# Two of eight tiles of a depthwise convolution on GpSimd instead of VectorE

**Profiler page.** How to read it: one execution, slowest core, us unless ns; L and a number is a source line. 1 busy time by engine, 2 the same in 40 slices (tenths; PEclk the granted TensorE clock), 3 DMA queues, 4 the chain that set the end, 5 groups by cost and what they waited for, 6 DMA issues and landing times.

```text
span 1843.0 us, 33216 instructions
## 1 busy us (share of the span) xinstructions
PE 1744.8 (95%) x12232; PEld 1599.7 (87%) x12232; DVE 1252.0 (68%) x2120; ACT 880.3 (48%) x1411; POOL 74.3 (4%) x119
## 2 busy tenths in 40 slices
PE   6999999999999999999989999999799999899998
PEld 5899998888999889998778999899677788879997
DVE  6877778568777877766556555599985564455554
ACT  2444466544444434445665444536255654554443
POOL 2000012100000100000000000100000000000000
PEclk9999999999999999999999999999899999999999
DMA  9898857657888698854336655444432155336562
GB/s 354 306 302 290 293 132 206 131 203 259 304 292 294 164 339 287 288 169 138 115 93 162 191 185 180 136 139 151 131 86 69 46 183 183 115 102 204 179 188 68
DMA packets 123657, 352.78 MB, mean 191 GB/s; under 512 B 9850, under 2 KB 52874, under 8 KB 114224
## 3 DMA queue, kind: packets, MB, share of 16 engines
q1 hardware_dynamic: 108128, 262.18, 44.9%
q10 hardware_dynamic: 12432, 78.65, 12.6%
q0 software_dynamic: 3008, 10.74, 1.8%
HBM read 347.31 MB, written 4.22 MB: 191 GB/s over the span
## 4 chain that ended last, share of the span: by engine, by line
PE 72%; DVE 14%; ACT 6%; issue 5%; DMA 2%; POOL 0%; ACTq 0%; DVEq 0%; POOLq 0%
PE ps L779 61%; DVE w_lo L189 4%; DVE arena L2655 3%; ACT w_hi L183 2%; DMA arena<-in_mod_w 2%; PE ps L354 2%; PE ps L2962 1%; DVE arena L344 1%; PE ps L3044 1%; DVE resid L1193 1%; PE ps L647 1%; PE ps L390 1%; DMA arena<-in_small 1%; PE ps L377 1%; PE ps L3022 1%
## 5 line engine op out<-in xcount | busy, mean ns | idle before, releaser
L779 PE MATMUL ps<-t_hi,w_hi 128*128 128x256 f32 (+1 forms) x2616 | 750.1, 287 | 13.5 <-DVE t_lo L708 6.1
L779 PE MATMUL ps<-t_lo,w_hi 128*128 128x256 f32 (+1 forms) x2616 | 742.0, 284 | 0.0
L779 PE MATMUL ps<-t_hi,w_lo 128*128 128x256 f32 (+1 forms) x2616 | 741.8, 284 | 0.0
L779 PEld LDWEIGHTS ps<-t_hi,w_hi 128*128 128x128 f32 (+1 forms) x2616 | 501.5, 192 | 31.0 <-issue 16.0
L779 PEld LDWEIGHTS ps<-t_lo,w_hi 128*128 128x128 f32 (+1 forms) x2616 | 501.6, 192 | 2.1
L779 PEld LDWEIGHTS ps<-t_hi,w_lo 128*128 128x128 f32 (+1 forms) x2616 | 501.6, 192 | 0.2
L1054 DVE TENSOR_TENSOR w_lo<-raw,w_hi 128x1024 fp32r<-128x1024 f32 x258 | 313.6, 1224 | 156.9 <-ACT w_hi L1043 156.9
L189 DVE TENSOR_TENSOR w_lo<-raw,w_hi 128x1024 fp32r<-128x1024 f32 x240 | 289.0, 1221 | 159.2 <-ACT w_hi L183 159.1
L1043 ACT ACTIVATE w_hi<-raw 128x1024 fp32r<-128x1024 f32 x258 | 269.1, 1053 | 175.0 <-PE ps L779 172.5
L183 ACT ACTIVATE w_hi<-raw 128x1024 fp32r<-128x1024 f32 x240 | 248.8, 1053 | 154.8 <-PE ps L779 111.2
L779 PE MATMUL ps<-w_hi,g_hi 128*128 128x512 f32 x440 | 176.5, 401 | 6.2 <-DVE g_lo L1085 5.7
(11 more groups left out here) (339 smaller groups left out, 1688.3 us busy)
## 6 DMA issues: line engine op xcount, KB each, us to landing
raw<-in_stream SPq DMA_DIRECT2D x498, 512.0 KB, 4.3
arena<-in_mod_w ACTq DMA_DIRECT2D x72, 1024.0 KB, 7.2
grow<-gate_scratch POOLq DMA_DIRECT2D x6, 512.0 KB, 8.7
u_scratch<-u_keep ACTq DMA_DIRECT2D x1, 3072.0 KB, 34.6
arena<-u_scratch POOLq DMA_DIRECT2D x8, 256.0 KB, 3.6
small<-in_small POOLq DMA_DIRECT2D x1, 1368.0 KB, 11.5
resid<-in_x POOLq DMA_DIRECT2D x1, 1024.0 KB, 18.5
arena<-in_mem POOLq DMA_DIRECT2D x1, 1024.0 KB, 5.3
```

The lines of the kernel that those rows point to most:

```text
L779: last = TE.matmul(out, lhs, rhs, start=start and i == 0, stop=stop and i == 2)
```

**Old kernel.**

| what | value |
|---|---|
| time, median of 3 runs | 1838.27 us (1837.46 to 1839.38) |
| profiled execution's own time, and its span | 1844.98 us, 1843.0 us |
| TensorE busy (PE) | 1744.8 us, 95% |
| VectorE busy (DVE) | 1252.0 us, 68% |
| ScalarE busy (ACT) | 880.3 us, 48% |
| GpSimd busy (POOL) | 74.3 us, 4% |
| 1250 to 1300 us of the span | PE 49.25, DVE 50.00, ACT 25.24, POOL 2.25 us |
| 1300 to 1323.5 us | PE 17.75, DVE 23.50, ACT 7.58 us |
| 1323.5 to 1332 us | PE 1.79, DVE 6.84 us, TensorE's clock 0.50 |
| 1332 to 1396 us (attention, 16 steps) | PE 64.00, DVE 46.92, ACT 35.67, POOL 2.90 us |
| longest wait of TensorE there | L2925 for VectorE's L2913, 12.0 us |
| taps on VectorE | L2651 x8 (0.403 us) and L2655 x240 (0.473 us), from 1202 to 1372 us |
| GpSimd's zeroing of `act_s`, L2666 | 1248.85 us |
| channel sums, L3068 | from 1396.98 us |

**Computes.**

```python
def conv_module(u, dw_w, dw_b, ln_g, ln_b, pw_w):
    a, gt = jnp.split(u, 2, axis=-1)
    v = a * jax.nn.sigmoid(gt)
    v = lax.conv_general_dilated(
        v, dw_w[:, None, :], window_strides=(1,),
        padding=((CONV_WIDTH - 1, 0),),          # 31 taps
        dimension_numbers=("NWC", "WIO", "NWC"),
        feature_group_count=CONV_CH) + dw_b      # 1024 channels
    v = jax.nn.silu(layer_norm(v, ln_g, ln_b))
    return v @ pw_w

def hybrid_mixer(h, w_in, ...):
    (u_conv, q, kc, vc, ks, vs, kw, vw, g_nsa_heads, g_conv, g_attn) = jnp.split(h @ w_in, SPLIT_POINTS, axis=-1)
    conv_out = conv_module(u_conv, ...)
    nsa_out = nsa_attention(q, kc, vc, ks, vs, kw, vw, g_nsa_heads, ...)
    y = jax.nn.sigmoid(g_conv) * conv_out + jax.nn.sigmoid(g_attn) * nsa_out
    return y @ w_out
```

**Modification.** The list of VectorE's taps now holds three pairs of tiles instead of four. Tiles 6 and 7 go to a second list, which `pool_taps` empties on GpSimd: a product into the new buffer `tap_part` and an addition to `cv`, each of which waits for the one before. It is called with 2 (one tap for each of the two tiles) after each weight split and in each of the first 16 attention steps, once tile 7 is there. Waits that meant GpSimd's zeroing now name it, so that they do not wait for the taps.

```diff
+        tap_part = sb("tap_part", [P, L])
...
+        margins_zero = G.n
...
-        pending = [(pair, k, k + 1) for pair in range(KT // 2) for k in range(31)]
+        pending = [(pair, k, k + 1) for pair in range(KT // 2 - 1) for k in range(31)]
+        pool_pending = [(tile, k) for k in range(31) for tile in (6, 7)]
+        pool_tapped = {}
+
+        def pool_taps(n):
+            if 7 not in cin_step:
+                return
+            for _i in range(min(n, len(pool_pending))):
+                tile, k = pool_pending.pop(0)
+
+                @block.gpsimd
+                def _(pool):
+                    if k == 0:
+                        pool.wait_ge(V.sem, cin_step[tile])
+                        GE.tensor_scalar(cv[:, tile, :], cin[:, tile, 0:L], col("dw_w", tile), col("dw_b", tile),
+                                           ALU.mult, ALU.add).then_inc(G.sem, G.up())
+                    else:
+                        pool.wait_ge(G.sem, G.n)
+                        GE.tensor_scalar(tap_part[:, :], cin[:, tile, k:k + L], col("dw_w", 8 * k + tile), None,
+                                           ALU.mult).then_inc(G.sem, G.up())
+                        pool.wait_ge(G.sem, G.n)
+                        GE.tensor_tensor(cv[:, tile, :], cv[:, tile, :], tap_part[:, :], ALU.add).then_inc(G.sem, G.up())
+                pool_tapped[tile] = G.n
...
         def three_taps():
             for _i in range(3):
                 next_taps()
+            pool_taps(2)
...
-                dve.wait_ge(G.sem, G.n)
+                dve.wait_ge(G.sem, margins_zero)
...
+        weights_zero = G.n
...
-            act.wait_ge(G.sem, G.n)
+            act.wait_ge(G.sem, margins_zero)
...
-            dve.wait_ge(G.sem, G.n)
+            dve.wait_ge(G.sem, weights_zero)
...
                 pe.wait_ge(V.sem, ready[0])
                 pe.wait_ge(A.sem, ready[1])
+                pe.wait_ge(G.sem, pool_tapped[7])
...
-                assert not pending
+                assert not pending and not pool_pending
...
             if step < SUM_AT[0]:
                 next_taps()
                 next_taps()
+                pool_taps(2)
```

**Outcome.** New time over old: 1.0096, so slower.

| what | before | changed |
|---|---|---|
| time, median | 1838.74 us (1837.46 to 1839.38, 4 runs) | 1856.66 us (1854.22 to 1861.70, 4 runs) |
| ratio, 95% interval | 1 | 1.0096 (1.0080 to 1.0112) |
| span of the profiled execution | 1843.0 us | 1854.1 us |

The profiled execution of the kernel before lay 6 us above its median, so the spans differ by only 11.1 us while the medians differ by 17.9. I therefore compare stretches that start at a common point: the last product that makes an input tile of the convolution (L2629 before, L2654 after), at 1244.9 us before and 1242.1 us after.

The account below looks back on a forecast made before the run. The prediction took VectorE's gapless queue ahead of the softmax of the compressed keys to set the time. 61 us of GpSimd holding VectorE less 10 us of moved taps gave +51 us: 1886 us, range 1845 to 1912.

Parts of the forecast that it names:

- VectorE's queue is the path: During the first six channel tiles' convolution, VectorE works without a gap and sets the time; compressed keys' softmax follows at 1323.50 us.
- The gain: Ahead of the softmax of the compressed keys, about 24 of 62 moved instructions leave VectorE: 24 x 0.40 = 9.6 us less.
- Turns on a shared access: Where VectorE and GpSimd overlap, they hold each other up at SBUF: split 1.42 instead of 1.22 us, addition 1.62 instead of 0.63.
- The cost: In VectorE's chain with no slack, GpSimd's 122 instructions add 61 us by holding VectorE.
- The price: On VectorE beside GpSimd's work, each GpSimd instruction holds VectorE for about 0.5 us.
- The number: From about 1249 us, all 122 GpSimd instructions, 62 products and 60 additions, were counted as holding VectorE.
- The delayed bias loads: In GpSimd's queue, behind 38 taps: should VectorE win most turns instead, their delay costs some 30 us.
- The way to a faster kernel: In short instructions the engines hardly disturb each other, GpSimd ends near 1350 us, 9.6 us gained: 1829 us; chance faster 0.11.

**Why the prediction had the right sign and too large a size.**

**The main cause.** While GpSimd multiplies and adds for tiles 6 and 7, VectorE's taps, which read two tensors from SBUF, get longer: the two engines take turns. In the stretch where VectorE is never idle and sets the time, that lengthens its queue by more than the moved taps shorten it. From the last input tile of the convolution to the softmax of the compressed keys it took 78.5 us before and 94.6 us after, +16.1 us, beside +17.9 us for the whole kernel. With GpSimd's taps left out of the changed kernel that stretch took 69.3 us, so they cost 25.3 us. The whole kernel took 1830.2 us with GpSimd's taps left out, 1831.4 us with GpSimd as busy but only writing zeros, 1856.7 us with its taps, and 1873.8 us with the same GpSimd work added beside a VectorE that keeps all tiles.

**VectorE's queue is the path: right.** The prediction said that taps and weight splits run without a gap and that the softmax of the compressed keys stands right behind them. In all runs the time of the kernel moved with the start of that softmax: -9.2 us there and -10.8 in all without GpSimd's taps, -8.8 and -9.5 with only zeroings, +1.1 and +1.2 with GpSimd's products but not its additions, +29.5 and +32.9 with all tiles on VectorE and GpSimd's work beside them.

**The gain: right.** 24 taps of 0.40 us were said to leave the stretch, 9.6 us. Without GpSimd's taps the stretch fell by 9.2 us.

**Turns on a shared access: right in kind.** The trace before had shown it, with a split at 1.42 instead of 1.22 us and a GpSimd addition at 1.62 instead of 0.63. In the changed kernel a tap beside an addition took 0.96 us instead of 0.47. The Trainium skill, "SBUF — State Buffer", section "Who interferes with whom", says that a VectorE instruction with two SBUF inputs contends with a GpSimd instruction that reads SBUF and not with one that only writes it. The run in which GpSimd only wrote zeros agrees: VectorE's taps lasted 0.476 us beside 109 us of them. That run also left GpSimd's arithmetic out, so no run here shows by itself that the reading is what costs.

**The cost: the step that failed.** The prediction put 0.5 us on each of 122 GpSimd instructions, 61 us. Both factors were too large.
- The price. The rows that the prediction read had VectorE held for 0.20 us (a split) and 0.38 us (a product); 0.5 lies above both, and no row was given for it. 0.49 us turned out right for an addition, which reads two tensors. A product reads one and held a tap for only 0.14 to 0.23 us, though it lasts longer (0.98 us against 0.74). With the additions left out it was 0.20 us for each product. One weight split and six taps of VectorE took 4.84 us instead of 3.52 with two additions and two products beside them, so the mean is 0.33 us.
- The number. The prediction let all 122 fall where VectorE's queue is full. But GpSimd is slowed as well: a product beside a weight split took 2.03 us instead of 0.98. It is also slower alone than was reckoned: product and addition followed each other in 1.90 us undisturbed, which makes nearly 120 us for its work and not about 100. Its 38th tap was done at 1331.2 us, and only about 77 of the 122 instructions started ahead of the softmax. The others fell into the attention loop, where TensorE sets the time and VectorE was busy for only 37.7 of 62.2 us (47.6 of 64.9 before). There they cost nothing that shows. That holds for a VectorE with room: when it kept all tiles and so had taps to do in that loop too, TensorE waited 3.8 us for it.

77 x 0.33 = 25.4 us, less 9.2, is +16.2 us, where the prediction had 61 - 10 = +51. The same price fits the run with all tiles on VectorE: 88 x 0.33 = 29.0 us, where the stretch grew by 29.5.

**The softmax to the channel sums: 2.2 us back, by TensorE's clock.** This took 71.4 us after and 73.6 before. The softmax itself took 0.5 us more (7.3 against 6.8). In what follows TensorE is busy nearly throughout, and it had waited idle for the softmax; its clock was granted at the lower of its two levels until 1342.6 us before and until 1350.3 us after. Before, then after (PE, PEld, DVE, ACT, POOL busy, granted clock, DMA share, GB/s):

```profile
1330.20:1342.60 12.40, 12.39 (x49) 10.54 (x50) 8.16 (x26) 4.49 (x12) 0.00 (x0) 0.50 0.29 86
1342.60:1397.00 54.40, 53.55 (x341) 39.97 (x340) 40.56 (x154) 31.67 (x87) 2.90 (x4) 1.00 0.31 88
...
1344.00:1350.30 6.30, 6.26 (x24) 5.13 (x24) 2.82 (x6) 2.52 (x4) 5.94 (x5) 0.50 0.29 86
1350.30:1408.10 57.80, 56.95 (x365) 42.96 (x364) 35.99 (x138) 33.77 (x95) 35.34 (x40) 1.00 0.31 92
```

Three kernels with little or no GpSimd work in this part took 66.8, 66.5 and 65.8 us for it, with 12.4, 11.8 and 10.2 us of it at the lower level (the kernel before, the one with products alone, the one without GpSimd's taps): about 0.45 us for each us at the lower level. By this estimate the changed kernel, with 6.3 us, should take 64.0 us, and it took 64.1. So the 45 instructions of GpSimd in the loop cost next to nothing, and the clock gave 2.7 us back. Why the low level ended sooner after the longer wait stays open.

**What stays open.** From the last input tile to the end the two profiled executions differ by 13.9 us: +16.1 to the softmax, -2.2 from there to the channel sums, and nothing after them (446.0 us both times). The medians differ by 17.9. The profiled execution of the kernel before was itself 6 us above its median. It reached the last input tile at 1244.9 us, 2.8 us later than that of the changed kernel, so a part of the 6 us lies ahead of the change; the rest is not located. The clock is a likely place: other executions of the kernel before took 1842.8 to 1845.2 us where the mean granted clock was 0.990, and 1838.1 to 1840.3 us where it was 0.994.

**The delayed bias loads: seen, and without a price.** They stood behind 38 taps in GpSimd's queue, and the first left at 1331.1 instead of 1293.8 us. They needed 3.3 to 6.1 us to land, and the last left at 1332.7 us, so all had landed by 1339, ahead of the attention loop at 1345.9. No row shows a wait for them.

**The way to a faster kernel** that the prediction named, 1829 us with no disturbance, is the time of the kernel that leaves GpSimd's taps out, 1830.2 us. What stood against it was real.

**What to carry to other kernels.**

Giving work to GpSimd does not relieve a full VectorE when both read SBUF: here moving 31 taps for each of two tiles took 9.2 us off the part of VectorE's queue that counts and put 25.3 us on it. Price each GpSimd instruction by how long it delays the VectorE instruction beside it (here 0.49 us for one that reads two tensors, 0.20 us for one that reads one), and count only those that run while VectorE's queue is what sets the time. Zeroing cost nothing beside VectorE's two-input taps, but a scaling with one tensor input (tensor_scalar, 128x256) took 0.61 us beside it instead of 0.35. Reading work belongs where VectorE has idle time.

**What was not expected of the hardware.**

- How long GpSimd holds VectorE is not how long its instruction lasts. A product of 0.98 us held it for about 0.20 us, an addition of 0.74 us for 0.49 us.
- Who started first is not who goes first. The split started 0.10 us after GpSimd's product (1265.81 against 1265.71 us), kept its 1.21 us, and the product took 2.03. A tap that started 0.06 us after GpSimd's addition (1267.88 against 1267.82 us) was the one that waited.
- A GpSimd instruction that only writes is not harmless to every VectorE instruction: two-input taps stayed at 0.476 us beside zeroings, a scaling of one tensor went from 0.35 to 0.61 us.
- The engines fall into a fixed rhythm, 4.84 us long in the changed kernel and repeated with few exceptions from 1261 to 1319 us, so a few rows of one turn price the whole stretch.
